# Neighbourhood attention in a fused two-block kernel: six of eight weight matrices are turned by VectorE and a DMA exchange

## The diff under test

The weights of heads 0 to 5 are no longer transposed by TensorE. Right after the shares VectorE transposes the 32x32 blocks of the head's matrix into one of two buffers; SyncE writes the blocks to DRAM in four transfers, one slot later loads them in exchanged order into a buffer of that head, both between the weight loads. Heads 6 and 7 stay as they were. The outputs of pairs 0, 1 and 2 are computed in slots 20, 22 and 24 (before: 18, 20 and 22), those of pair 3 in slot 24 as before, in bank 0. The evictions of the outputs follow in slots 21, 23 and 25. Each head has a buffer of its own for the turned weights. The waits on counters that had counted eight transposes count two.

```diff
+NA_SENT = 6
+NA_KEPT = NA_H - NA_SENT
+NA_BANK = (3, 3, 3, 0)
...
+        na_dram = nc.dram_tensor("na_scratch", (NA_SENT, 16, 32, P), F32, kind="Internal").ap()
...
-        na_scores, na_probs, na_probsT = scr[0], scr[1:3], scr[3:5]
+        na_scores, na_probs = scr[0], scr[1:3]
+        na_probsT = [part(2048 + 512 * h, 512) for h in range(4)] + scr[3:5] + [part(9216 + 512 * h, 512) for h in range(2)]
+        na_turned_P = [aux[:, 3072 + 512 * i:3584 + 512 * i] for i in range(2)]
...
+            def na_save(h):
+                sp.wait_ge(na_turned, h + 1)
+                for a in range(4):
+                    rows = slice(32 * a, 32 * a + 32)
+                    sp.dma_start(na_dram[h].rearrange("y i k -> i y k")[:, :, rows],
+                                 na_turned_P[h % 2][rows, :].rearrange("p (y j) -> p y j", j=32)).then_inc(na_saved, 16)
+
+            def na_load(h):
+                sp.wait_ge(na_saved, 64 * (h + 1))
+                sp.dma_start(na_probsT[h].rearrange("p (x n) -> p x n", n=P),
+                             na_dram[h].rearrange("(x b) i n -> (b i) x n", b=4)).then_inc(na_landed, 16)
+
+            def na_sent(slot):
+                if 0 <= slot - 23 < NA_SENT:
+                    na_load(slot - 23)
+                if 0 <= slot - 22 < NA_SENT:
+                    na_save(slot - 22)
+
             for b, (name, j) in enumerate(MIX_BLOCKS):
                 for half in range(2):
                     square(U_MIX + 2 * b + half, w_mix, MIX_COLS[name] // BANK + j, half)
+                    na_sent(2 * b + half)
...
             def na_outputs_of(pair):
-                pe.wait_ge(at_p, 2 * pair + 2)
+                if 2 * pair < NA_SENT:
+                    pe.wait_ge(na_landed, 16 * (2 * pair + 2))
+                else:
+                    pe.wait_ge(at_p, NA_KEPT)
                 pe.wait_ge(proj_out, PB_MIX + 7)
-                pe.wait_ge(ch_lo, CH_NA + pair)
+                pe.wait_ge(ret_out, RET_H)
+                if pair == 3:
+                    pe.wait_ge(at_m, NA_H)
+                else:
+                    pe.wait_ge(ch_lo, CH_NA + pair)
...
-                    if 0 <= slot - 18 < NA_H and slot % 2 == 0:
-                        na_outputs_of(slot // 2 - 9)
-                    if 0 <= slot - 16 < NA_H:
+                    if slot in (20, 22, 24):
+                        na_outputs_of(slot // 2 - 10)
+                    if slot == 24:
+                        na_outputs_of(3)
+                    if NA_SENT <= slot - 16 < NA_H:
                         na_weights_T(slot - 16)
...
# ScalarE
-                if 0 <= slot - 17 < NA_H:
+                if NA_SENT <= slot - 17 < NA_H:
                     h = slot - 17
-                    act.wait_ge(at_t, h + 1)
-                    if h >= 2:
-                        act.wait_ge(at_o, 2 * (h // 2))
-                    act.activation(na_probsT[h % 2], bank(2), ACT.Copy).then_inc(at_p, 1)
+                    act.wait_ge(at_t, h - NA_SENT + 1)
+                    act.activation(na_probsT[h], bank(2), ACT.Copy).then_inc(at_p, 1)
...
-                if 0 <= slot - 19 < NA_H and slot % 2 == 1:
-                    pair = (slot - 19) // 2
+                for pair in {21: (0,), 23: (1,), 25: (2, 3)}.get(slot, ()):
...
# VectorE, after the shares of head h
+                    if h < NA_SENT:
+                        vec.wait_ge(na_shares, h + 1)
+                        if h >= 2:
+                            vec.wait_ge(na_saved, 64 * (h - 1))
+                        vec.transpose(na_turned_P[h % 2].rearrange("p (m t k) -> p m t k", m=NT, t=NT),
+                                      na_probs[h % 2].rearrange("p (t m k) -> p m t k", m=NT, t=NT))\
+                           .then_inc(na_turned, 1)
```

More of the change, by code:

```diff
@@ L348, in two_blocks_kernel @@
         na_shares = sem("na_shares")
+        na_turned, na_saved, na_landed = sem("na_turned"), sem("na_saved"), sem("na_landed")
         at_shares = sem("at_shares")
@@ L514, in _ @@
                 square(u + n, w_na, n, 0)
+                na_sent(2 * N_MIX + n)
             for n in range(2):
@@ L517, in _ @@
                     square(u + 2 + 2 * n + half, w_ret, n, half)
+                    na_sent(2 * N_MIX + 2 + 2 * n + half)
             for i in range(4):
@@ L978, in na_weights_T @@
                 pe.wait_ge(ret_out, RET_H)
-                if h >= 1:
-                    pe.wait_ge(at_p, h)
+                if h > NA_SENT:
+                    pe.wait_ge(at_p, h - NA_SENT)
                 for m in range(NT):
@@ L988, in na_outputs_of @@
             def na_outputs_of(pair):
-                pe.wait_ge(at_p, 2 * pair + 2)
+                if 2 * pair < NA_SENT:
+                    pe.wait_ge(na_landed, 16 * (2 * pair + 2))
+                else:
+                    pe.wait_ge(at_p, NA_KEPT)
                 pe.wait_ge(proj_out, PB_MIX + 7)
-                pe.wait_ge(ch_lo, CH_NA + pair)
+                pe.wait_ge(ret_out, RET_H)
[3 more added lines that the diff above has]
+                    pe.wait_ge(ch_lo, CH_NA + pair)
+                off = NA_BANK[pair] * BANK
                 for m in range(NT):
@@ L994, in na_outputs_of @@
                         h = 2 * pair + e
-                        mm = pe.matmul(ps[NA_D * e:NA_D * e + NA_D, 3 * BANK:3 * BANK + SEQ], nv[:, m, h * NA_D:(h + 1) * NA_D],
-                                       na_probsT[e][:, m * SEQ:(m + 1) * SEQ], start=m == 0, stop=m == NT - 1)
+                        mm = pe.matmul(ps[NA_D * e:NA_D * e + NA_D, off:off + SEQ], nv[:, m, h * NA_D:(h + 1) * NA_D],
+                                       na_probsT[h][:, m * SEQ:(m + 1) * SEQ], start=m == 0, stop=m == NT - 1)
                 mm.then_inc(at_o, 2)
@@ L1017, in _ @@
             pe.wait_ge(gated, 2)
-            pe.wait_ge(at_p, NA_H)
+            pe.wait_ge(at_p, NA_KEPT)
             pe.wait_ge(ch_lo, CH_NA + 4)
@@ L1085, in weights_T @@
                         pe.wait_ge(at_shares, c + 1)
-                    pe.wait_ge(at_p, ab + c)
+                    pe.wait_ge(at_p, ab - NA_SENT + c)
                     if c == 4 and not diff:
@@ L1095, in outputs @@
                 def outputs(c):
-                    pe.wait_ge(at_p, ab + c + 1)
+                    pe.wait_ge(at_p, ab - NA_SENT + c + 1)
                     outputs_taken(c)
@@ L1481, in mix_out @@
                     act.wait_ge(ret_y, RET_H)
+                    act.wait_ge(at_o, 4)
                 func = {"rg": ACT.Silu, "gr": ACT.Sigmoid, "gn": ACT.Sigmoid}.get(name, ACT.Copy)
@@ L1519, in _ @@
                     if h >= 2:
-                        act.wait_ge(at_t, h - 1)
+                        act.wait_ge(na_turned, h - 1)
                     for t in range(NT):
@@ L1525, in _ @@
                     ins.then_inc(at_e, 1)
-                if 0 <= slot - 19 < NA_H and slot % 2 == 1:
-                    pair = (slot - 19) // 2
+                for pair in {21: (0,), 23: (1,), 25: (2, 3)}.get(slot, ()):
+                    off = NA_BANK[pair] * BANK
                     act.wait_ge(at_o, 2 * pair + 2)
-                    act.activation(hT_hi[:, pair, :], ps[:, 3 * BANK:3 * BANK + SEQ], ACT.Copy).then_inc(ch_act, 1)
+                    act.activation(hT_hi[:, pair, :], ps[:, off:off + SEQ], ACT.Copy).then_inc(ch_act, 1)
                 split_hi(u + slot + AHEAD)
@@ L1559, in weights_out @@
                 def weights_out(c):
-                    act.wait_ge(at_t, ab + c + 1)
+                    act.wait_ge(at_t, ab - NA_SENT + c + 1)
                     act.wait_ge(at_o, ab + c)
@@ L2379, in _ @@
                     vec.tensor_tensor(y_nat[:, :, col], y_nat[:, :, col], silu_rg[j], ALU.mult).then_inc(gated, 1)
-                if 0 <= slot - 19 < NA_H and slot % 2 == 1:
-                    pair = (slot - 19) // 2
+                for pair in {21: (0,), 23: (1,), 25: (2, 3)}.get(slot, ()):
+                    off = NA_BANK[pair] * BANK
                     vec.wait_ge(ch_act, CH_NA + pair + 1)
-                    vec.tensor_tensor(hT_lo[:, pair, :], ps[:, 3 * BANK:3 * BANK + SEQ], hT_hi[:, pair, :].bitcast(F32),
+                    vec.tensor_tensor(hT_lo[:, pair, :], ps[:, off:off + SEQ], hT_hi[:, pair, :].bitcast(F32),
                                       ALU.subtract).then_inc(ch_lo, 1)
@@ L2458, in scores @@
                     elif not diff and c >= 2:
-                        vec.wait_ge(at_t, ab + c - 1)
+                        vec.wait_ge(at_t, ab - NA_SENT + c - 1)
                     for e in range(2):
@@ L2470, in combine @@
                     vec.wait_ge(at_e, ab + c + 1)
-                    vec.wait_ge(at_t, ab + c)
+                    vec.wait_ge(at_t, ab - NA_SENT + c)
                     first, second = total[:, c % 4, 0:NT], total[:, c % 4, NT:2 * NT]
```

## The program it belongs to

```python
def _token_mixing(u, w_in, ...):
    rq, rk, rv, rg, nq, nk, nv, g_ret, g_na = jnp.split(u @ w_in, points, axis=-1)
    y = _bidirectional_retention(q, k, heads(rv, RET_V_DIM), ...)
    y_ret = (jax.nn.silu(rg) * y) @ w_ret_out
    y_na = _neighborhood_attention(na_heads(nq), na_heads(nk), na_heads(nv), rel_bias) @ w_na_out
    merged = jax.nn.sigmoid(g_ret) * y_ret + jax.nn.sigmoid(g_na) * y_na
    return merged @ w_out

def _neighborhood_attention(q, k, v, rel_bias):          # per head
    s = jnp.where(col_mask, q @ k.T * DH ** -0.5 + bias, NEG_INF)
    p = jax.nn.softmax(s)
    return p @ v
```

## Where the time went without the edit

| what | value |
|---|---|
| time, median of 3 runs | 1203.67 us |
| the profiled execution's own time; its span | 1204.34 us; 1202.5 us |
| TensorE matmul busy | 1190.7 us, 99% |
| VectorE / ScalarE / GpSimd busy | 951.1 us, 79% / 622.3 us, 52% / 100.7 us, 8% |
| granted TensorE clock, mean | 0.998 |
| TensorE busy from 340 to 350 us | 9.79 of 10 us |
| ScalarE busy from 340 to 350 us | 9.91 of 10 us |
| the transposes of the weights, L985 | 32, from 301.4 to 351.1 us |
| ScalarE's copies of them, L1500 | 8, 4.7 us, mean 588 ns |
| the output products, L995 | 32, from 314.8 to 357.4 us |

### Its profile

The page is one execution under the profiler, slowest core; times in us unless marked ns, Lnnn a source line. Parts: engine busy times, 40 slices in busy tenths (PEclk is TensorE's granted clock), DMA queues, the critical chain, the costliest instruction groups (busy, mean ns, idle before and its releaser), DMA issues.

```text
span 1202.5 us, 14724 instructions
## 1 busy us (share of the span) xinstructions
PE 1190.7 (99%) x5734; PEld 976.3 (81%) x5734; DVE 951.1 (79%) x1382; ACT 622.3 (52%) x851; POOL 100.7 (8%) x153
## 2 busy tenths in 40 slices
PE   9999999999999999999999999999999999999997
PEld 7888888888778888888887778888887778888885
DVE  7799868977766689888786768898998888775656
ACT  7445346465774464334465657443446576643441
POOL 2110130221300010000000000000100000000000
PEclk9999999999999999999999999999999999999999
DMA  9999896874655489899467547888856764566640
GB/s 318 345 334 326 308 300 188 289 246 161 179 175 172 152 294 355 311 314 324 166 217 252 155 124 273 266 305 280 310 191 216 244 175 140 178 220 214 192 159 35
DMA packets 167830, 282.71 MB, mean 235 GB/s; under 512 B 23361, under 2 KB 97553, under 8 KB 167761
## 3 DMA queue, kind: packets, MB, share of 16 engines
q1 hardware_dynamic: 148368, 213.93, 53.7%
q0 software_dynamic: 19232, 67.77, 16.8%
q10 hardware_dynamic: 160, 0.07, 0.0%
HBM read 274.61 MB, written 7.13 MB: 234 GB/s over the span
## 4 chain that ended last, share of the span: by engine, by line
PE 89%; DVE 4%; ACT 3%; issue 2%; DMA 1%; SPq 0%; DVEq 0%
PE ps L549 23%; PE ps L551 22%; PE ps L550 22%; PE ps L882 7%; PE ps L881 3%; ACT hi_w L1205 2%; PE ps L801 2%; PE ps L749 1%; DVE lo_w L1721 1%; PE ps L628 1%; PE ps L755 1%; PE ps L1092 1%; PE ps L958 1%; DMA w_raw<-in_diff_w_in 1%; ACT area L1522 1%
## 5 line engine op out<-in xcount | busy, mean ns | idle before, releaser
L1721 DVE TENSOR_TENSOR lo_w<-w_raw,hi_w 128x2048 fp32r<-128x2048 f32 x194 | 440.8, 2286 | 66.0 <-ACT hi_w L1205 65.6
L1205 ACT ACTIVATE hi_w<-w_raw 128x2048 fp32r<-128x2048 f32 x195 | 370.2, 1916 | 60.5 <-DMA w_raw<-in_ffn_w_in 15.5
L549 PE MATMUL ps<-hi_w,xT 128*128 128x512 f32 x848 | 338.8, 400 | 0.0
L551 PE MATMUL ps<-lo_w,xT 128*128 128x512 f32 x848 | 331.0, 390 | 0.0
L550 PE MATMUL ps<-hi_w,xT 128*128 128x512 f32 x848 | 330.4, 390 | 0.0
L549 PEld LDWEIGHTS ps<-hi_w,xT 128*128 128x128 f32 x848 | 159.3, 188 | 36.6 <-issue 5.0
L549 PE MATMUL ps<-hi_w,hT_hi 128*128 128x512 f32 x480 | 188.3, 392 | 0.0
L551 PEld LDWEIGHTS ps<-lo_w,xT 128*128 128x128 f32 x848 | 159.2, 188 | 34.4
L551 PE MATMUL ps<-lo_w,hT_hi 128*128 128x512 f32 x480 | 187.0, 389 | 0.0
L550 PE MATMUL ps<-hi_w,hT_lo 128*128 128x512 f32 x480 | 186.8, 389 | 0.0
L550 PEld LDWEIGHTS ps<-hi_w,xT 128*128 128x128 f32 x848 | 159.5, 188 | 31.0
(11 more groups left out here) (324 smaller groups left out, 1153.3 us busy)
## 6 DMA issues: line engine op xcount, KB each, us to landing
w_raw<-in_ffn_w_in SPq DMA_DIRECT2D x86, 512.0 KB
aux<-in_ada_w POOLq DMA_DIRECT2D x34, 1024.0 KB, 6.9
w_raw<-in_mlp_w_up SPq DMA_DIRECT2D x32, 1024.0 KB
w_raw<-in_mlp_w_down SPq DMA_DIRECT2D x32, 1024.0 KB
w_raw<-in_w_mix_in SPq DMA_DIRECT2D x26, 1024.0 KB
w_raw<-in_ffn_w_out SPq DMA_DIRECT2D x22, 1024.0 KB
area<-in_ada_w POOLq DMA_DIRECT2D x14, 1024.0 KB, 6.0
w_raw<-in_moba_w_in SPq DMA_DIRECT2D x12, 1024.0 KB
```

The costliest lines, as they stand in the source:

```text
L549: pe.matmul(dst, lhs_hi, rhs_hi, start=start, stop=False)
L551: return pe.matmul(dst, lhs_hi, rhs_lo, start=False, stop=stop)
L1205: act.activation(hi_w[:, ring_slot(u), :], w_raw[:, ring_slot(u), :], ACT.Copy).then_inc(w_hi, 1)
L1721: vec.tensor_tensor(lo_w[:, ring_slot(u), :], w_raw[:, ring_slot(u), :], hi_w[:, ring_slot(u), :].bitcast(F32), ALU.subtract).then_inc(w_l ...
```

## Measured

The kernel needs nearly the same time, 0.13% more.

The changed kernel takes 1205.36 us (median of 21 runs, 1204.31 to 1207.28) against 1203.74 us before (21 runs); the ratio is 1.0013, 95% interval 1.0007 to 1.0019. It is slower by about 1.6 us, where 2.9 us less were forecast. The profiled execution took 1206.39 us, its span is 1204.6 us.

The account below looks back on a forecast made before the run. The prediction took TensorE to bound the kernel in the mixing stage: 1203.7 - 2.6 (six transpose groups) - 0.3 (earlier shares) = 1200.8 us, with the added VectorE work and exchange hidden; range 1199.7 to 1202.6 us.

Parts of the forecast that it names:

- TensorE bounds the kernel there, so work taken off it shortens the time: Mixing stage: TensorE's matmuls fill the span without a gap, so removing six of eight transpose groups saves time unless feeders lag.
- wait of 0.67 us: At 344.75 us one transpose group waited for VectorE's shares; up to half a microsecond might go, 0.3 us counted.
- Six groups of transposes cost 2.6 us: TensorE, mixing stage: a group of four transposes between two products costs 0.44 us, so six removed save 2.6 us.
- ScalarE loses an eviction of 0.59 us a head, so the shares come earlier, 0.3 us: Nearly full ScalarE drops one 0.59 us eviction per head, so VectorE's shares come somewhat earlier; 0.3 us gain counted.
- The output products keep their number: Stage's end: same number of output products, last two pairs together, evictions hidden behind a several-us projection; no cost counted.
- The exchange and VectorE's added work hide: Six 0.62 us block transposes fit VectorE's 18.2 us idle; save and load, about 6 us each, fit two 6-7 us slots.
- the rival of the forecast: SyncE's weight queue: saves taking 10 us cost six slots some 3 us lead each; ring dry, about 1207 us; slower 0.07.

## Looking back

### Why the prediction was wrong

The forecast was 1200.8 us, 2.9 us less; the change cost 1.6 us. The main cause: around the change TensorE isn't what bounds the kernel. A loop of VectorE and ScalarE runs at 7.31 us per slot in both kernels, and the work taken off TensorE lies outside it, so nothing was gained. The loss has two parts by the medians: 1.0 us for TensorE's clock, which fell behind a new wait of 2.3 us (1205.36 us, 1204.34 with the waits filled), and 0.6 us for output products that the change moved behind the loop's end (1203.72 us with them put back, the waits filled and the exchange left out).

**"TensorE bounds the kernel there, so work taken off it shortens the time": this step failed.** The matmuls do fill the span (99%), and the profile's chain of waits gives TensorE 89% of it. But both are averages. In the stretch from 288 to 344 us the chain runs through mask, scores and minimum on VectorE, exp and high split on ScalarE, and the low split on VectorE, since both engines work in order: ScalarE's split stands behind its exp, which waits for VectorE's minimum, and VectorE's next mask stands behind its low split, which waits for ScalarE. TensorE needed 14.31 us for two slots (308.58 to 322.89 us between transposes of two heads), 7.16 us each; so it was busy almost all the time and yet 0.15 us per slot quicker than the loop, and by 344.75 us it had caught up and waited. That wait of 0.67 us in the trace before was taken for a small loss to be recovered; it was the sign of the limit. With VectorE's addition of the mask left out of both kernels the loop is 0.7 us shorter, TensorE is the limit, and the change gains 2.54 us (1203.39 to 1200.85 us). The Trainium skill says in "Perfetto Trace Analysis", Optimization Strategies, that when the matmul engine waits for others, the engines that block the critical path are to be optimized; these two runs agree, with the 2.54 us.

**"Six groups of transposes cost 2.6 us": about right as a size of TensorE's work**, as the 2.54 us show (open by some 1 us; the traces of these two kernels show 3.37 us in this stretch). In the kernel as it is they became waits: 0.3, 1.3 and 2.3 us, together 3.9 us. That is more than the six groups, as eight output products had left this stretch too. Head 6 began only 0.17 us earlier, and that is the loop's doing: one eviction of outputs, 0.27 us in the loop, now comes later, so the step from 319.4 us took 7.31 us instead of 7.58.

**"ScalarE loses an eviction of 0.59 us a head, so the shares come earlier, 0.3 us": failed.** Those evictions stood ahead of exp, where ScalarE waits for VectorE's minimum anyway; the wait ahead of exp only grew, from 3.93 us (at 306.87 us before) to 4.41 us (at 306.95 us after).

**"The output products keep their number": true, but their place counts.** Before, the eight products of the third pair stood in slot 22, ahead of the loop's last wait, where TensorE had time to spare. The change puts them into slot 24, behind the loop's end, where TensorE is the limit. With the products put back, TensorE's waits filled and the exchange left out, head 6 to the retention's transposes took 18.41 us and the kernel 1203.72 us; with the waits filled alone it was 19.23 us and 1204.34 us.

**What the forecast left out: the clock.** Behind the wait of 2.33 us the granted clock fell from 1.00 to 0.50 for some 3 us, and the products were 0.43 us apart instead of 0.23. With TensorE's waits filled by transposes of the identity the clock stayed at 1.00, and the kernel took 1204.34 us, 1.0 us less. The changed kernel's 21 executions bear it out: the five with a mean granted clock of 0.996 took 1206.11 to 1206.74 us, the nine with 0.998 or 0.999 took 1204.75 to 1205.66 us, and the seven with 0.997 lie on both sides. The Trainium skill, "TensorE: Matmul & The Clock Gate", Part 1: The HAM clock gate, gives the clock two states, 2.4 and 1.2 GHz; the rows agree (1.00 and 0.50, with 0.81 where a stretch has both). Of a kernel's start it says that the number of matmuls at the lower clock varies from run to run; no run here shows that for the start. Behind this wait it varies: the same 2.3 us left the clock at 1.00 in the profiled execution of the kernel without the exchange, and the changed kernel's times spread over 3 us (1204.31 to 1207.28), with the waits filled over 0.7 us.

In the profiled executions the three parts add up: 0.17 us earlier at head 6, 0.85 us for the moved products (19.23 - 18.38), 1.58 us for the clock (20.81 - 19.23): 2.26 us, which is 365.39 - 363.13.

**"The exchange and VectorE's added work hide": right.** A block transpose took 0.71 us (0.62 forecast) and fitted into VectorE's idle time; the loop's step stayed at 7.31 us. A save landed after 4.8 us and a load after 5.4 us, where about 6 us each were forecast. SyncE did wait for the saves, 8.9 us in six waits, the longest 1.8 us; the rival of the forecast, that these waits run the ring of weights dry, had counted some 3 us of lead lost a slot. The DMA share rose from 0.60 to 0.92, but ScalarE's splits waited for no weight from 295 to 360 us. Without the exchange TensorE's waits are the same, and the kernel took 1206.29 us, no less.

What stays open: without the exchange single executions took up to 1209.15 us. The clock may fall further or elsewhere in them, but their mean granted clock (0.996 to 0.998) doesn't order their times (1209.15 us at 0.997), and only one execution's trace was seen, at 1204.6 us. Why the clock falls behind the wait in one execution and not in another is not shown either.

### What to carry to other kernels

An engine that is busy all the time need not be the limit: compare its time per step with the step of the loop that feeds it, and read the chain of waits in the stretch of the change, not its share of the whole span. Where a feeder loop of other engines is as long as TensorE's own step, work taken off TensorE turns into waiting, and the kernel can end up slower than with the work, because the clock can fall behind such a wait. Work that hides in such a wait is free there and costs its full time once it is moved behind the loop's end.

### What the runs showed of the hardware that was not expected

Behind a wait of 2.3 us in an otherwise almost full stream of matmuls the granted clock fell to 0.50 for some 3 us in one execution, and not in another kernel's execution with a wait of the same length; a wait of 1.3 us at 329 us was followed by no fall. Thirty useless transposes of 0.11 us in the waits took the kernel from 1205.36 to 1204.34 us. The saves of 32-element runs and the loads of weights in one queue brought the DMA share to 0.92 over 50 us without delaying a split of a weight.
